# A q projection in column tiles for own and preceding rows, with the gate work and the decay rows moved ahead

## The diff under test

The q products are made for two sets of rows. Tile 0 takes the own 64 tokens as two column tiles, one for each half of the 1024 columns; tile 1 takes the 32 preceding tokens as four column tiles of 256 columns. The order of the stream becomes kv0, kv1, kv2, q0, q1. The column sums of squares stand directly behind the gates' input product, and a further column of them is made for the 32 rows. `h_own` is made by ScalarE and no longer by VectorE. The decay rows leave by ScalarE's queue as soon as they are made; SyncE waits for them, loads the rows of group 0 and the first tile of group 1, and puts the other two tiles of group 1 behind the second z tile. VectorE runs the key convolution of group 0 between the gate steps and evacuates both value tiles before the mask.

```diff
-    tiles = [("kv", (0, 0)), ("kv", (0, 1)), ("q", 0), ("kv", (0, 2)), ("q", 1)]
+    tiles = [("kv", (0, 0)), ("kv", (0, 1)), ("kv", (0, 2)), ("q", 0), ("q", 1)]
-SOON, LATER = 5, 8
-Q_SUMS, Q_TURN = 3, 4
+GATES_AFTER, SUMS_AFTER = 3, 6
+KEYS_AFTER = 1
+PRIOR = 32
+PRIOR_COLS = 2 * P
...
             load_wide(1, 1)
-            load_kv(1)
+            sp.wait_ge(rows_out, 16)
+            load_rows(0)
+            load_kv_tile(1, 0)
             for n in range(NZ):
...
                 if n == 0:
-                    sp.wait_ge(gc_rows_made, 1)
-                    sp.dma_start(decay_rows, gc_rows[:, :]).then_inc(rows_out, 16)
-                    sp.wait_ge(rows_out, 16)
-                    load_rows(0)
                     sp.wait_ge(squares_in_bank, 1)
                 elif n == 1:
...
+                    sp.wait_ge(h_lo_ready, KD)
                 else:
-                    sp.wait_ge(big_used, n - 1)
+                    sp.wait_ge(big_used, 2)
                 load_wide(s, 2 + n)
+                if n == 1:
+                    load_kv_tile(1, 1)
+                    load_kv_tile(1, 2)
...
-                    pe.wait_ge(big_in[c], 16)
                     pe.wait_ge(h_own_ready, KD)
-                mm = nc.tensor.matmul(bank[stream_bank(st)][:, :], h_own[:, k, :], big[c][:, k, :],
-                                      start=(k == 0), stop=(k == KD - 1))
+                    for s in range(2):
+                        pe.wait_ge(big_in[s], 16)
+                if c == 0:
+                    for s in range(2):
+                        mm = nc.tensor.matmul(bank[stream_bank(st)][s * OWN:(s + 1) * OWN, :], h_own[:, k, P - OWN:P],
+                                              big[s][:, k, :], start=(k == 0), stop=(k == KD - 1))
+                else:
+                    for n in range(P // PRIOR):
+                        columns_n = slice(n % 2 * PRIOR_COLS, (n % 2 + 1) * PRIOR_COLS)
+                        mm = nc.tensor.matmul(bank[stream_bank(st)][n * PRIOR:(n + 1) * PRIOR, 0:PRIOR_COLS],
+                                              h_own[:, k, P - OWN - PRIOR:P - OWN], big[n // 2][:, k, columns_n],
+                                              start=(k == 0), stop=(k == KD - 1))
...
-            for k in range(SOON):
-                project_kv(0, 1, k)
-
             pe.wait_ge(squares_added, KD - 1)
...
+            for n in range(P // PRIOR):
+                mm = nc.tensor.matmul(bank[3][n * PRIOR:(n + 1) * PRIOR, NT + 1:NT + 2], xsq[:, 0, T - OWN - PRIOR:T - OWN],
+                                      ones[:, 0:1], start=True, stop=True)
             mm.then_inc(squares_in_bank, 1)
-            for k in range(SOON, LATER):
+            for k in range(GATES_AFTER):
                 project_kv(0, 1, k)
...
-            for k in range(Q_SUMS):
-                project_q(0, k)
+            for k in range(GATES_AFTER, SUMS_AFTER):
+                project_kv(0, 1, k)
...
-            for k in range(Q_TURN, KD):
+            for k in range(KD):
+                project_kv(0, 2, k)
+            for k in range(KEYS_AFTER):
                 project_q(0, k)
-            for k in range(HALF):
-                project_kv(0, 2, k)
             pe.wait_ge(gc_rows_made, 1)
             turn_keys(0)
             key_products(0)
-            for k in range(HALF, KD):
-                project_kv(0, 2, k)
+            for k in range(KEYS_AFTER, KD):
+                project_q(0, k)
             for k in range(KD):
                 project_q(1, k)
...
+            for k in range(KD):
+                nc.scalar.activation(h_own[:, k, :], xt[:, k, T - P:T], ACT.Copy, scale=mixw[:, k:k + 1]).then_inc(h_own_ready, 1)
             act.wait_ge(ba_in_bank, 1)
...
             nc.scalar.copy(gc_rows[:, :], bank[5][0:HEADS * NT, P:2 * P]).then_inc(gc_rows_made, 1)
+            act.wait_ge(gc_rows_made, 1)
+            act.dma_start(decay_rows, gc_rows[:, :]).then_inc(rows_out, 16)
...
-            evac_q(0)
             take_keys(0)
...
-            evac_q(1)
+            for c in range(2):
+                evac_q(c)
...
-            for k in range(KD):
-                nc.vector.tensor_scalar(h_own[:, k, :], xt[:, k, T - P:T], mixw[:, k:k + 1], None, ALU.mult).then_inc(h_own_ready, 1)
...
+            convolve_k(0, CONV - 1)
             dve.wait_ge(gate_act, 6)
...
-            evac_kv(0, 1)
-            dve.wait_ge(gate_act, 7)
-            dve.wait_ge(gate_dve, 10)
-            for j in range(CONV - 1, -1, -1):
+            for j in range(CONV - 2, -1, -1):
                 convolve_k(0, j)
+            for u in range(1, TILES_GROUP):
+                evac_kv(0, u)
+            dve.wait_ge(gate_act, 7)
+            dve.wait_ge(gate_dve, 10)
...
             unit_plus_n(0)
-            evac_kv(0, 2)
```

More of the change, by code:

```diff
@@ L203, in build @@
         rs_row = sb("rs_row", [P, T])
-        rs_col = sb("rs_col", [P, NT + 1])
+        rs_col = sb("rs_col", [P, NT + 2])
         rs_own = rs_col[:, NT:NT + 1]
+        rs_prior = rs_col[:, NT + 1:NT + 2]
         finw = sb("finw", [P, COLS], at=rs_at)
@@ L720, in turn_q @@
                 evacuated(pe, STREAM.index(("q", c)))
-                for j in range(HALF):
+                for j in range(HALF if c == 0 else PRIOR_COLS // P):
                     f = HALF * c + j
@@ L789, in _ @@
             for n in range(2):
-                mm = nc.tensor.matmul(bank[3][n * OWN:(n + 1) * OWN, NT:NT + 1], xsq[:, 0, T - OWN:T], ones[:, 0:1], start=True, stop=True)
+                nc.tensor.matmul(bank[3][n * OWN:(n + 1) * OWN, NT:NT + 1], xsq[:, 0, T - OWN:T], ones[:, 0:1], start=True, stop=True)
+            for n in range(P // PRIOR):
+                mm = nc.tensor.matmul(bank[3][n * PRIOR:(n + 1) * PRIOR, NT + 1:NT + 2], xsq[:, 0, T - OWN - PRIOR:T - OWN],
+                                      ones[:, 0:1], start=True, stop=True)
             mm.then_inc(squares_in_bank, 1)
-            for k in range(SOON, LATER):
+            for k in range(GATES_AFTER):
                 project_kv(0, 1, k)
@@ L801, in _ @@
             mm.then_inc(ba_turned, 1)
-            for k in range(LATER, KD):
+            for k in range(GATES_AFTER, SUMS_AFTER):
                 project_kv(0, 1, k)
-            for k in range(Q_SUMS):
-                project_q(0, k)
             pe.wait_ge(ident_in, 16)
@@ L813, in _ @@
                              start=True, stop=True).then_inc(sums_in_bank, 1)
-            for k in range(Q_SUMS, Q_TURN):
-                project_q(0, k)
-            pe.wait_ge(ident_in, 16)
+            for k in range(SUMS_AFTER, KD):
+                project_kv(0, 1, k)
             pe.wait_ge(gate_dve, 9)
@@ L1150, in _ @@
             nc.scalar.activation(rs_row[:, :], bank[4][:, :], ACT.Ln, bias=biases[:, B_EPS:B_EPS + 1], scale=1.0 / D).then_inc(rs_ln_done, 1)
-            nc.scalar.activation(rs_col[:, :], bank[3][:, 0:NT + 1], ACT.Ln, bias=biases[:, B_EPS:B_EPS + 1], scale=1.0 / D).then_inc(rs_ln_done, 1)
+            nc.scalar.activation(rs_col[:, :], bank[3][:, 0:NT + 2], ACT.Ln, bias=biases[:, B_EPS:B_EPS + 1], scale=1.0 / D).then_inc(rs_ln_done, 1)
             for n, factors in enumerate((rs_row, rs_col)):
@@ L1166, in evac_q @@
             def evac_q(c):
+                width = (COLS, PRIOR_COLS)[c]
                 act.wait_ge(big_used, c + 1)
-                nc.scalar.activation(qtok[:, c * COLS:(c + 1) * COLS], bank[stream_bank(STREAM.index(("q", c)))][:, :], ACT.Copy,
-                                     scale=rs_col[:, NT - 1:NT]).then_inc(own_evac, 1)
+                nc.scalar.activation(qtok[:, c * COLS:c * COLS + width], bank[stream_bank(STREAM.index(("q", c)))][:, 0:width],
+                                     ACT.Copy, scale=(rs_own, rs_prior)[c]).then_inc(own_evac, 1)
             def evac_qt(c):
                 act.wait_ge(qt_done, c + 1)
-                nc.scalar.copy(qraw[:, HALF * c:HALF * (c + 1), 0:OWN + PADC],
-                               b4[stream_bank(STREAM.index(("qt", c)))][:, :, P - OWN - PADC:P]).then_inc(own_evac, 1)
+                turned = b4[stream_bank(STREAM.index(("qt", c)))]
+                if c == 0:
+                    nc.scalar.copy(qraw[:, :, PADC:PADC + OWN].rearrange("p (s j) i -> p s j i", s=2),
+                                   turned.rearrange("p j (s i) -> p s j i", s=2)).then_inc(own_evac, 1)
+                else:
+                    nc.scalar.copy(qraw[:, :, 0:PADC].rearrange("p (n j) i -> p n j i", j=2),
+                                   turned[:, 0:2, :].rearrange("p j (n i) -> p n j i", i=PRIOR)[:, :, :, PRIOR - PADC:PRIOR]
+                                   ).then_inc(own_evac, 1)
             def evac_z(n):
@@ L1432, in evac_kv, with convolve, convolve_k, convolve_v @@
                                         ALU.mult).then_inc(kv_evac, 1)
+            def convolve(g, j, tile, acc, first_st, step, done, per_round, at):
+                src = raw[:, tile, j:j + T].rearrange("p (t i) -> p t i", i=P)
```

(22 more changed lines are left out.)

## What the kernel has to compute

```
h = rmsnorm(x, mix_norm_w)                       # 512 tokens x 1024
proj = h @ w_in                                  # q | k | v | z | b | a
qkv = silu(causal_depthwise_conv(proj[q, k, v], conv_w))    # width 4: token t needs t-3 .. t
q, k = l2norm(q), l2norm(k)
beta = sigmoid(b);  g = -exp(a_log) * softplus(a + dt_bias)
o = gated_delta_rule_chunked(q, k, v, g, beta)   # decay = exp(cumsum(g)_i - cumsum(g)_j)
o = o * rsqrt(mean(o * o) + EPS) * norm_w * silu(z)
x = x + o @ w_out
x = rmsnorm(x + (silu(h2 @ w_gate) * (h2 @ w_up)) @ w_down, final_norm_w)   # h2 = rmsnorm(x, ffn_norm_w)
```

## Where the time went without the edit

| | |
|---|---|
| median time, 3 runs | 475.48 us |
| the profiled execution | 479.81 us, span of its slowest core (5) 478.0 us |
| spans of the other cores | 470.7 to 473.7 us |
| TensorE busy | 457.4 us (96%) |
| VectorE, ScalarE, GpSimd busy | 305.9, 256.1, 146.5 us |
| chain that ended last | TensorE 87%, VectorE 5%, DMA 2% |
| DMA | 76.70 MB, mean 160 GB/s |

### Its profile

One profiled execution on the slowest core, in us unless ns is written; L12 is line 12 of the kernel. 1 busy time (PEld: TensorE's weight loads), 2 busy tenths in 40 slices (PEclk: granted clock), 3 DMA queues, 4 the chain that ended last, 5 costly groups with the idle time before them and its releaser, 6 DMA issues.

```text
span 478.0 us, 7800 instructions; the slowest of 8 cores (470.7 to 478.0 us)
## 1 busy us (share of the span) xinstructions
PE 457.4 (96%) x2887; PEld 344.6 (72%) x2887; DVE 305.9 (64%) x630; ACT 256.1 (54%) x647; POOL 146.5 (31%) x139
## 2 busy tenths in 40 slices
PE   2899997999999999999999999999999999999996
PEld 1566775688888888898899888889887675233432
DVE  2967779345987895987788689698767743100000
ACT  4526349462586478468548836954975652021111
POOL 2535009013653363184247228316400200000000
PEclk9999999599999999999999999999999999999999
DMA  7997994981211121111112111001407959999980
GB/s 212 316 329 254 341 300 169 328 295 63 94 46 45 44 90 45 39 51 45 45 45 89 46 44 45 1 1 45 175 2 228 322 213 310 326 330 342 345 333 22
DMA packets 10484, 76.70 MB, mean 160 GB/s; under 512 B 1168, under 2 KB 1616, under 8 KB 6992
## 3 DMA queue, kind: packets, MB, share of 16 engines
q1 hardware_dynamic: 10448, 76.22, 47.5%
HBM read 75.92 MB, written 0.29 MB: 159 GB/s over the span
## 4 chain that ended last, share of the span: by engine, by line
PE 87%; DVE 5%; DMA 2%; issue 2%; POOL 1%; SPq 1%; ACT 1%; DVEq 0%; ACTq 0%
PE bank L699 27%; PE bank L944 9%; PE bank L1085 8%; PE bank L933 8%; PE bank L1106 4%; PE bank L749 3%; PE bank L971 3%; PE bank L711 3%; DMA wraw<-in_kv_tiles 2%; PE bank L858 2%; PE bank L865 2%; PE bank L837 2%; DVE va L1479 2%; PE bank L734 2%; DVE qacc L1538 2%
## 5 line engine op out<-in xcount | busy, mean ns | idle before, releaser
L1286 ACT CAST yr<-bank 128x512 fp32r<-128x512 f32 (+1 forms) x192 | 89.5, 519 | 81.9 <-PE bank L944 81.8
L699 PE MATMUL bank<-h_hi,wlo 128*128 128x512 f32 x192 | 86.8, 452 | 10.9 <-DVE wlo L1400 9.0
L1618 DVE TENSOR_TENSOR pmat<-bank,cst 128x512 fp32r<-128x512 f32 (+1 forms) x112 | 72.1, 645 | 10.4 <-PE bank L944 7.5
L699 PE MATMUL bank<-h_hi,whi 128*128 128x512 f32 x192 | 76.1, 396 | 0.0
L699 PE MATMUL bank<-h_lo,whi 128*128 128x512 f32 x192 | 75.5, 393 | 0.0
L660 POOL CAST whi<-wraw 128x512 fp32r<-128x512 f32 x47 | 38.3, 815 | 113.2 <-PE bank L699 92.2
L933 PEld LDWEIGHTS bank<-pmat,yr 128*128 128x128 f32 x384 | 55.4, 192 | 22.1 <-DVE pmat L1618 12.2
L662 POOL TENSOR_TENSOR wlo<-wraw,whi 128x512 fp32r<-128x512 f32 x47 | 65.6, 1395 | 3.8
L944 PE MATMUL bank<-yr,pmat 128*128 128x256 f32 (+1 forms) x384 | 64.5, 291 | 0.0
L933 PE MATMUL bank<-pmat,yr 128*128 128x128 f32 x384 | 57.7, 273 | 3.5 <-DVE pmat L1618 3.4
L944 PEld LDWEIGHTS bank<-yr,pmat 128*128 128x128 f32 x384 | 52.3, 194 | 0.0
(11 more groups left out here) (219 smaller groups left out, 767.4 us busy)
## 6 DMA issues: line engine op xcount, KB each, us to landing
big<-in_wide_tiles SPq DMA_DIRECT2D x6, 2048.0 KB, 16.9
wraw<-in_kv_tiles SPq DMA_DIRECT2D x23, 512.0 KB, 3.5
late<-in_ffn_tiles SPq DMA_DIRECT2D x5, 2048.0 KB, 15.8
big<-in_out_tiles SPq DMA_DIRECT2D x4, 2048.0 KB, 11.6
big<-in_ffn_tiles SPq DMA_DIRECT2D x4, 2048.0 KB, 17.0
late<-in_down_tiles SPq DMA_DIRECT2D x3, 2048.0 KB, 21.4
dcmat<-decay_rows SPq DMA_DIRECT2D x8, 512.0 KB, 3.9
last<-in_ffn_tiles SPq DMA_DIRECT2D x2, 2048.0 KB, 18.6
```

The lines of the kernel that those rows point to most:

```text
L699: mm = nc.tensor.matmul(bank[stream_bank(st)][:, :], w[m % RING][:, k % HALF, :], r[:, k, :], start=(k == 0 and j == 0), stop=(k == KD - 1 ...
L1286: op = nc.scalar.copy(yr[:, a, 2 * hf:2 * hf + 2, lo_half:hi_half, :], pair[:, :, lo_half:hi_half, :])
L1618: nc.vector.tensor_tensor(pmat[:, a, :, 0:cut], b4[a][:, :, 0:cut], over_tiles(LEVEL0 + i)[:, :, 0:cut], ALU.mult).then_inc(pm_done, 1)
```

## Timing with the edit

Run time went up by 1.1%.

The changed kernel took 481.74 us (median of 4 runs, 479.46 to 522.14) against 474.98 us (4 runs, 472.92 to 476.3, one run of the kernel before more than in the table of the time before): 1.0106 times the time before, 95% interval 1.0057 to 1.0155, so about 5 us slower. The profiled execution took 483.06 us.

The account below looks back on a forecast made before the run. Up to the first half step TensorE was taken as the bound; of about 4 us gained there, 2.7 us was to pass through: 475.5 - 2.7 = 472.8 us, range 468.8 to 477.2.

Parts of the forecast that it names:

- The squares move into the 1.39 us: Before the first half step: sums of squares fill TensorE's wait for GpSimd's split, gaining 0 to 1.4 us by core.
- The bytes ahead of the rows of group 1 are the same: DMA queue: group 1's decay rows wait behind the wide tiles with unchanged bytes, so they come only 1 to 2 us earlier.
- The first half steps begin about 4 us earlier: Start stage: shorter q tile 1, fewer transposes and moved squares, less added sum columns, start the half steps about 4 us earlier.
- the further sum columns: Start stage on TensorE: four extra sum columns give back 0.4 us of the gain.
- Tile 1 of q takes 3.5 to 4 us: q products on TensorE: four overlapping column tiles of 256 columns take 3.5 to 4 us, removing about 3.2 us.
- Not all of that is kept: Group 1: exponentials wait for late decay rows, so half steps behind gain about 2 us plus some of VectorE's loss.
- The strongest way to the other side: TensorE idles 3 us ahead of group 1's exponentials; if one core always loses clock, 478 us; chance of slower 0.19.

## Looking back

### Why the prediction was wrong

The prediction was 472.8 us, faster; the kernel became about 5 us slower (ratio 1.0106, 1.0057 to 1.0155). The main cause is the new place of SyncE's wait. SyncE now waits for the decay rows of group 0 before it issues any weight tile of group 1. Until then the DMA engines run empty; from 50 to 68 us they were full in both kernels (share 0.93 or more), so the lost time is not made good, all that follows is moved later, and TensorE idles between 72 and 96 us for work that hangs on the decay rows of group 1. Its granted clock fell there on four of the eight cores in the profiled execution, to 0.76 to 0.86. Two pairs of kernels that differ in this alone show it. With the three weight tiles of group 1 issued ahead of the wait the changed kernel took 477.72 us (ratio to the kernel before 1.0026, 0.9993 to 1.0059) in place of 481.74 us (1.0106, an interval that just meets the other). With the sums of squares late in both, it took 475.23 us (1.0018, 0.9985 to 1.005) in place of 480.24 us (1.0099, 1.0063 to 1.0135).

The second cause is the sums of squares, which now stand ahead of the products that used to cover VectorE's adds. On a core whose adds are slow TensorE idles for them at 21 us, and its granted clock then fell to half. Moved forward alone in the kernel before, they made it 480.16 us against 475.27 (1.0089, 1.0054 to 1.0123). In the changed kernel their part is not clear of noise: 1.0106 with them early and 1.0099 with them late, or 1.0026 and 1.0018 once the tiles are ahead of the wait.

The two are tied together, because SyncE's wait hands a late start on to the queue. In the profiled execution of the changed kernel two cores had slow adds; their decay rows left at 40.3 and 41.8 us against 32.6 to 34.1 us on the six others, the sound cores below, and the queue stood until 42.1 and 43.6 us. Their first half steps came 7.2 and 8.7 us after the mean of the others and their ends 8.1 and 9.6 us after it, so on these two most of the loss was in the start. The kernel before with early sums also had a gap in its queue on the three cores with slow adds (DMA share 0.02 to 0.04 in 38 to 44 us). And putting the sums back in the changed kernel also moved the gates back, so that the decay rows left some 2 us later than on the sound cores and the queue's gap was longer. So the two runs that undid or made one thing alone do not give clean sizes for the changed kernel, and the parts do not simply add up.

Point by point:

- *The squares move into the 1.39 us in which TensorE waits for GpSimd's split, worth 0 to 1.4 us.* This step failed. It counted the place as free, and did not ask when the adds are ready beside GpSimd. On the two cores of the changed kernel where the split gets on first the six adds took 6.72 us in place of 3.69, TensorE idled 2.97 us and ran at half clock until 40 us, and the first half step came at 59.16 us and not at 50 (figures of the slower of the two). In the old order 15 products stood ahead of the sums, which were reached at 25.8 us, after even a slow add (24.4 us).
- *The bytes ahead of the rows of group 1 are the same, and I expect them only 1 to 2 us earlier.* This step failed as well, and it is the one behind the main cause. The bytes were the same, but the time in which the queue stands empty behind SyncE's wait was put at nothing: the DMA share in 32 to 38 us fell from 0.65 to 0.41 on a sound core and to 0.02 on a slow one, and the rows landed at 73 to 76 us on the sound cores, as before (72.5 to 75.8), and at 83 us on the slow ones.
- *The first half steps begin about 4 us earlier.* Right in kind on the six sound cores, but smaller: 49.9 to 51.4 us, in the mean 3.2 us earlier than on the same cores before (52.6 to 54.9). That is what the shorter q tile gives (7.03 to 3.66 us). The part of the squares brought nothing that can be seen, and the further sum columns cost about 0.2 us and not 0.4.
- *Tile 1 of q takes 3.5 to 4 us if all four column tiles overlap.* Right: 64 passes of 256 columns took 3.66 us, where 64 at the rate of the full passes before (16 of 512 columns in 7.03 us) would take about 14 us. The Trainium skill, "TensorEngine Tiling (Array Packing)", section "When to Use Tiling", gives four column tiles for a stationary operand of 32 columns, and the trace agrees with that number.
- *Not all of that is kept, as the exponentials of group 1 wait for the rows.* Right, and stronger than said: with the sums late again and the tiles ahead of the wait the first half step came at 51.1 us and not at 53.5 (means of the eight cores), seven of eight cores ended at 469.3 to 471.5 us, but one in the profiled execution fell to a clock of 0.78 in 72 to 84 us, and the median did not improve (ratio 1.0018, 0.9985 to 1.005). With the rows of group 1 sent ahead of the last z tile as well, they landed at 64 to 68 us, and TensorE waited 2.7 us for VectorE beside GpSimd instead.
- *The strongest way to the other side, an idle ahead of the exponentials and then half clock, 478 us.* The mechanism was real: with the sums late and the queue still empty, all eight cores lost clock between 72 and 96 us, and the time was 480.24 us. But it was given as the lesser chance and looked for in one place only; the same mechanism also struck at 21 us.

What is not settled: no run filled TensorE's wait with other products and left everything else as it was. That the idle brings the half clock is read from the cores that had one and those that had none, and it is not strict: with the sums late and the tiles ahead of the wait, three cores that were busy 8.5 to 9.4 of 12 us in 72 to 84 us kept the full clock, and one with 9.2 fell to 0.78. Nor was the empty queue tried alone in the kernel before. One more part of the change bears on the queue and was not tried: the third z tile now waits for both q tiles and is issued at 50 us (core 3), where core 5 before had it out by 40.2 us. It may be why the rows of group 1 came no earlier than before even with the tiles ahead of the wait. And how often a core has the slow adds is known from one profiled execution of each kernel only.

### What to carry to other kernels

Slack ahead of a wait is part of the schedule: before work is moved forward into an idle gap, ask when its inputs are ready in the worst core and the worst interleaving, not only in the profiled one. On many cores the slowest one decides, so a gain of 1 us on six cores is worth nothing if a new wait makes the other two 8 to 10 us longer. A wait put into a queue's program stops everything behind it, and hands every delay of what it waits for on to the transfers: issue what needs no wait first, and read the DMA share of the stretch, not only the bytes.

### What the runs showed of the hardware

- The same two instruction streams on VectorE and GpSimd, started within about 2 us of each other, went one of two ways: the six adds took 3.7 us and GpSimd's cast was held up (2.2 to 5.1 us in the traces before and after), or the adds took 6.3 to 6.7 us and the cast 0.6 to 1.2 us. All eight cores of the kernel before went the first way in its profiled execution; in the changed kernel two of eight went the second, and in the six other traces two to five. The kernel before with nothing but the sums moved had three such cores. So the kernel before should meet this too, though its one trace shows none; its 15 products ahead of the sums would cover it. The Trainium skill, "SBUF — State Buffer", section "SBUF: two separate sides", says that the pair of ports that the two share is locked by whoever starts first, for the whole instruction. The trace agrees that one blocks the other, but differs in the length: a cast on core 3 was held up over several adds (3.34 us against 0.61 alone), not over one of 0.62 us.
- The half clock (1.2 GHz) came on all five cores with an idle of 2.1 to 3.0 us ahead of the sums (a mean clock of 0.50 to 0.72 in 26 to 32 us), for a shorter time on two with 1.2 and 1.5 us (0.72), and not at all on another core with 1.5 us; an idle of 1.4 us in the kernel before cost no clock.
- Column tiles of 32 for fp32 overlapped nearly in full: 64 passes of 256 columns took 3.66 us, about 57 ns each, where 16 full passes of 512 columns took 7.03 us, about 220 ns for each 256 columns.
